# First layer's memory keys and values moved to other PSUM banks and steps

### What does this kernel compute?

```python
h = rms_norm(x, norm_mix_g[layer])
memn = rms_norm(mem, mem_norm_g[layer])
proj = h @ a_w_in[idx]
mix = hgrn2_mixer(proj[..., :-XA_WIDTH], lb_all[layer], a_o_norm_g[idx])
...
# memory_cross_attention(xq, memn, w_kv, q_g, k_g)
q = rms_norm(xq.reshape(B, T, XA_HEADS, XA_HEAD_DIM), q_g)
kv = memn @ w_kv
k = rms_norm(kv[..., :XA_WIDTH].reshape(B, M, XA_HEADS, XA_HEAD_DIM), k_g)
v = kv[..., XA_WIDTH:].reshape(B, M, XA_HEADS, XA_HEAD_DIM)
s = jnp.einsum('bthd,bmhd->bhtm', q, k).astype(jnp.float32) * (XA_HEAD_DIM ** -0.5)
p = jax.nn.softmax(s, axis=-1).astype(v.dtype)
...
x = x + jnp.concatenate([mix, xa], axis=-1) @ w_out
h2 = rms_norm(x, norm_mlp_g[layer])
x = x + squared_relu_mlp(h2, mlp_w_up[layer], mlp_w_down[layer])
```

### What was edited?

The memory's sum of squares and its keys and values go to the banks BA and BT. The keys are at the ends of steps 10 and 11, the values at the ends of steps 12 and 13, and each sum of squares of the keys comes one step after its keys. ScalarE copies the raw keys out of PSUM (`kv_raw_act`), and VectorE scales them from there. The square of the memory is made in two halves, its eight products with the gain and the norm two a step in steps 6 to 9. The weight tiles of the values come one head later in the order of loads.

```diff
@@ -387,7 +387,9 @@
                     W["kv", l] = wkv()
                 qv.append(win(h * 512 + 256))
                 if (l, h) == (0, 2):
-                    W["kv", l] = wkv()
+                    kv = wkv(range(2))
+                if (l, h) == (0, 3):
+                    W["kv", l] = kv + wkv(range(2, 4))
             W["fg", l], W["qv", l] = fg, qv
         elif KINDS[l] == 1:
             W["kvs", l] = win(0)
@@ -570,7 +572,8 @@
 
     def kv_bufs(l, hp=0):
         if l == 0:
-            return (mx(5, 0, [8, 256], F32), mx(7, 0, [8, 256], BF16), mx(5, 0, [2, 256], F32), mx(5, 2048, [2, 256], BF16))
+            return (mx(5, 0, [8, 256], F32), mx(7, 0, [8, 256], BF16), mx(5, 2048 * hp, [2, 256], F32),
+                    mx(5, 2048 + 1024 * hp, [2, 256], BF16))
         return (sc(16384, [8, 256], F32), sc(24576, [8, 256], BF16), mx(2, 2048 * hp, [2, 256], F32),
                 mx(3, 1024 * hp, [2, 256], BF16))
 
@@ -580,14 +583,23 @@
             sp.wait_ge(*h_ready(l - 1, 1, 3))
         sp.e.dma_start(out=mf, in_=mem_d.rearrange("k p t -> p k t")).then_inc(*up("memx", l, 16))
 
-    def kv_memn_dve(dve, l):
+    def kv_raw(hp):
+        return mx(6, 2048 * hp, [2, 256], F32)
+
+    def kv_raw_act(act, hp):
+        act.wait_ge(*at("pe_kvk", (0, hp)))
+        act.e.activation(kv_raw(hp), ps[:, kv_bank[0, hp][0], :].rearrange("p (a b) -> p a b", a=2), AF.Copy).then_inc(
+            *up("kvraw", (0, hp)))
+
+    def kv_memn_dve(dve, l, cs=range(8)):
         mf, memn, _, _ = kv_bufs(l)
         dve.wait_ge(*at("memx", l))
         if l == 0:
             dve.wait_ge(*at("rmem", 0))
-        dve.e.tensor_scalar(small[:, 2:3], V("xak%d" % l), V("xaq%d" % l), 128.0 ** -0.5, ALU.mult, ALU.mult).then_inc(
-            *up("kgain", l))
-        for c in range(8):
+        if 0 in cs:
+            dve.e.tensor_scalar(small[:, 2:3], V("xak%d" % l), V("xaq%d" % l), 128.0 ** -0.5, ALU.mult, ALU.mult).then_inc(
+                *up("kgain", l))
+        for c in cs:
             dve.e.scalar_tensor_tensor(memn[:, c, :], mf[:, c, :], V("nmem%d" % l, c), rmem[:], ALU.mult, ALU.mult).then_inc(
                 *up("memn", (l, c)))
 
@@ -595,7 +607,7 @@
         _, memn, _, ksq = kv_bufs(l, hp)
         wi = W["kv", l][hp]
         wt = wtile(wi)
-        pe.wait_ge(*hold(b, "kxa", (l, hp)))
+        pe.wait_ge(*hold(b, "kxa" if l > 0 else "kvraw", (l, hp)))
         pe.wait_ge(*at("memn", (l, 7)))
         pe.wait_ge(*landed(wi))
         for hh in range(2):
@@ -623,8 +635,6 @@
     def kv_rs_act(act, l, hp):
         _, _, krs, _ = kv_bufs(l, hp)
         act.wait_ge(*at("pe_kvs", (l, hp)))
-        if l == 0 and hp > 0:
-            act.wait_ge(*at("kxa", (l, hp - 1)))
         act.e.activation(krs, ps[:, kv_bank[l, hp][1], :].rearrange("p (a b) -> p a b", a=2), AF.Ln, bias=CC(C_EPSR),
                          scale=1.0 / 128).then_inc(*up("kvLn", (l, hp)))
         act.wait_ge(*at("kvLn", (l, hp)))
@@ -637,7 +647,12 @@
         dve.wait_ge(*at("kgain", l))
         if l > 0:
             dve.wait_ge(*at("pe_xPV", (l - 1, 15)))
-        dve.e.scalar_tensor_tensor(kxa[:, 2 * hp:2 * hp + 2, :], ps[:, b, :].rearrange("p (a b) -> p a b", a=2),
+        if l == 0:
+            dve.wait_ge(*at("kvraw", (l, hp)))
+            raw = kv_raw(hp)
+        else:
+            raw = ps[:, b, :].rearrange("p (a b) -> p a b", a=2)
+        dve.e.scalar_tensor_tensor(kxa[:, 2 * hp:2 * hp + 2, :], raw,
                                    small[:, 2:3], krs, ALU.mult, ALU.mult).then_inc(*up("kxa", (l, hp)))
 
     def kv_values_pe(pe, l, vp, b):
@@ -659,15 +674,15 @@
         act.e.activation(vxa[:, :, vp * 256:(vp + 1) * 256], ps[:, b, :].rearrange("p (a b) -> p a b", a=2),
                          AF.Copy).then_inc(*up("vxa", (l, vp)))
 
-    def rmem_act_sq(act):
+    def rmem_act_sq(act, p):
         mf, sq, _, _ = kv_bufs(0)
         act.wait_ge(*at("memx", 0))
-        act.e.activation(sq, mf, AF.Square).then_inc(*up("memsq", 0))
+        act.e.activation(sq[:, 4 * p:4 * p + 4, :], mf[:, 4 * p:4 * p + 4, :], AF.Square).then_inc(*up("memsq", p))
 
     def rmem_pe(pe, b):
         _, sq, _, _ = kv_bufs(0)
         pe.wait_ge(*hold(b, "rmemLn", 0))
-        pe.wait_ge(*at("memsq", 0))
+        pe.wait_ge(*at("memsq", 1))
         acc(pe, ps[:, b, 0:256], [(onesb, sq[:, c, :]) for c in range(8)]).then_inc(*up("pe_rmem", 0))
 
     def rmem_act(act, b):
@@ -1182,13 +1197,13 @@
                 kv_ones_pe(pe, l, 0)
                 kv_ones_pe(pe, l, 1)
             if l == 0 and i == 5:
-                rmem_pe(pe, BG_)
-            if l == 0 and 8 <= i < 12:
-                if i < 10:
-                    kv_keys_pe(pe, 0, i - 8, BG_, BF_)
-                    kv_ones_pe(pe, 0, i - 8)
-                else:
-                    kv_values_pe(pe, 0, i - 10, BG_)
+                rmem_pe(pe, BA_)
+            if l == 0 and i in (11, 12):
+                kv_ones_pe(pe, 0, i - 11)
+            if l == 0 and i in (10, 11):
+                kv_keys_pe(pe, 0, i - 10, BA_, BT_)
+            if l == 0 and i in (12, 13):
+                kv_values_pe(pe, 0, i - 12, BA_)
 
     def hg_o_pe(pe, l, k):
         H = hg_H(k)
@@ -1203,6 +1218,15 @@
 
     def hg_act(act, l):
         for i in range(NU + 3):
+            if l == 0 and i == 6:
+                rmem_act(act, BA_)
+            if l == 0 and i in (11, 12):
+                kv_sq_act(act, 0, i - 11)
+                kv_raw_act(act, i - 11)
+            if l == 0 and i in (13, 14):
+                kv_values_act(act, 0, i - 13)
+            if l == 0 and i in (12, 13):
+                kv_rs_act(act, 0, i - 12)
             if i >= 3:
                 k = i - 3
                 act.wait_ge(*at("pe_hO", (l, k)))
@@ -1265,16 +1289,8 @@
                     kv_values_act(act, l, n)
                 for n in range(2):
                     kv_rs_act(act, l, n)
-            if l == 0 and i == 4:
-                rmem_act_sq(act)
-            if l == 0 and i == 5:
-                rmem_act(act, BG_)
-            if l == 0 and 8 <= i < 12:
-                if i < 10:
-                    kv_sq_act(act, 0, i - 8)
-                    kv_rs_act(act, 0, i - 8)
-                else:
-                    kv_values_act(act, 0, i - 10)
+            if l == 0 and i in (3, 4):
+                rmem_act_sq(act, i - 3)
 
     def hg_dve(dve, l):
         idx = KINDS[:l].count(0)
@@ -1356,10 +1372,10 @@
                                            ALU.mult).then_inc(*up("hsgt", (l, i)))
             if l == 0 and i < 3:
                 nm_h_dve(dve, 0, 0, i + 1, range(4, 8))
-            if l == 0 and i == 7:
-                kv_memn_dve(dve, 0)
-            if l == 0 and 8 <= i < 10:
-                kv_keys_dve(dve, 0, i - 8)
+            if l == 0 and 6 <= i < 10:
+                kv_memn_dve(dve, 0, range(2 * (i - 6), 2 * (i - 6) + 2))
+            if l == 0 and i in (12, 13):
+                kv_keys_dve(dve, 0, i - 12)
             for u in {NU: (0, 1), NU + 1: (2, 3, 4), NU + 2: (5, 6, 7)}.get(i, ()):
                 opm_dve(dve, l, u)
 
```

More of the change, by code:

```diff
@@ L170 @@
 SHARED = {"lbexp": "start_act", "esink": "start_act",
-          "memsq": "kv_act", "rmemLn": "kv_act", "rmem": "kv_act", "kvsq": "kv_act", "kvLn": "kv_act", "kvrs": "kv_act",
+          "memsq": "kv_act", "rmemLn": "kv_act", "rmem": "kv_act", "kvsq": "kv_act", "kvraw": "kv_act", "kvLn": "kv_act", "kvrs": "kv_act",
           "hrr0": "fill_pool", "hS0": "fill_pool", "svone": "fill_pool", "u2pad": "fill_pool",
```

### What did one profiled run look like?

The page is one execution under the profiler, slowest core; times in us unless marked ns, Lnnn a source line. Parts: engine busy times, 40 slices in busy tenths (PEclk is TensorE's granted clock), DMA queues, the critical chain, the costliest instruction groups (busy, mean ns, idle before and its releaser), DMA issues.

```text
span 3436.9 us, 54682 instructions; the slowest of 8 cores (3428.9 to 3436.9 us)
## 1 busy us (share of the span) xinstructions
PE 3297.6 (96%) x18866; PEld 1608.3 (47%) x18866; DVE 1554.7 (45%) x2427; ACT 1773.9 (52%) x2757; POOL 830.8 (24%) x996
## 2 busy tenths in 40 slices
PE   6899999999999999999999979999999999999999
PEld 2566444444454444444445434444456564444444
DVE  5678453123567553222165564221178874621122
ACT  4678454432667455322557665224458884534422
POOL 3688221000232112000220001000058881200000
PEclk9999999999999999999999999999999999999999
DMA  6232123323251113333264603432332221233323
GB/s 149 36 45 32 25 31 56 37 37 44 32 62 14 19 25 52 41 37 37 31 95 108 127 1 45 54 38 37 43 50 36 28 32 25 31 42 38 38 37 111
DMA packets 260921, 160.04 MB, mean 47 GB/s; under 512 B 6832, under 2 KB 249776, under 8 KB 260656
## 3 DMA queue, kind: packets, MB, share of 16 engines
q0 software_dynamic: 226928, 116.24, 27.4%
q1 hardware_dynamic: 33728, 40.31, 3.7%
HBM read 255.98 MB, written 16.78 MB: 79 GB/s over the span
## 4 chain that ended last, share of the span: by engine, by line
PE 88%; DVE 6%; issue 3%; ACT 2%; DMA 1%; POOL 0%; DVEq 0%; ACTq 0%; SPq 0%; POOLq 0%
PE ps L437 84%; PE ps L543 1%; DVE scr L1331 1%; PE ps L1562 1%; DVE hT L563 1%; PE ps L1569 1%; DVE scr L1355 1%; DMA wslot<-win 0%; DVE scr L1338 0%; DVE mixT L1350 0%; DVE scr L2048 0%; PE ps L1148 0%; DMA wslot<-wup 0%; PE ps L447 0%; DMA xT<-x 0%
## 5 line engine op out<-in xcount | busy, mean ns | idle before, releaser
L437 PE MATMUL ps<-hT,wslot 128*128 128x512 bf16 x6880 | 1536.6, 380 | 11.4 <-DVE scr L1355 6.4
L437 PE MATMUL ps<-mixT,wslot 128*128 128x512 bf16 (+1 forms) x4576 | 1063.8, 381 | 35.1 <-ACT mixT L2032 11.5
L437 PEld LDWEIGHTS ps<-hT,wslot 128*128 128x128 bf16 x6880 | 665.4, 98 | 798.6 <-issue 23.8
L927 DVE TENSOR_TENSOR xT<-ps,xT 128x512 f32<-128x512 f32 x512 | 353.9, 691 | 1218.6 <-PE ps L437 1216.7
L908 ACT ACTIVATE scr<-ps 128x512 f32<-128x512 f32 x512 | 304.7, 595 | 869.9 <-PE ps L437 868.2
L437 PEld LDWEIGHTS ps<-mixT,wslot 128*128 128x128 bf16 x4576 | 448.0, 98 | 581.5 <-issue 58.1
L437 PE MATMUL ps<-scr,wslot 128*128 128x512 bf16 (+1 forms) x1120 | 274.1, 370 | 0.0
L910 ACT ACTIVATE mixT<-scr 128x512 bf16<-128x512 f32 x384 | 242.0, 630 | 35.9 <-ACT scr L908 1.1
L424 POOL DMA_DIRECT2D wslot<-wdn x64 | 56.2, 878 | 788.6 <-PE ps L437 788.6
L424 POOL DMA_DIRECT2D wslot<-wup x64 | 56.5, 883 | 693.4 <-PE ps L437 693.4
L437 PEld LDWEIGHTS ps<-scr,wslot 128*128 128x128 bf16 x1120 | 109.3, 98 | 122.5
(11 more groups left out here) (168 smaller groups left out, 3340.5 us busy)
## 6 DMA issues: line engine op xcount, KB each, us to landing
wslot<-wup POOLq DMA_DIRECT2D x64, 512.0 KB, 6.2
wslot<-wdn POOLq DMA_DIRECT2D x64, 512.0 KB, 5.7
wslot<-win POOLq DMA_DIRECT2D x53, 512.0 KB, 6.1
wslot<-wout POOLq DMA_DIRECT2D x23, 512.0 KB, 5.8
xT<-x SPq DMA_DIRECT2D x8, 1024.0 KB, 20.3
wslot<-wkv POOLq DMA_DIRECT2D x16, 512.0 KB, 7.0
y<-xT SPq DMA_DIRECT2D x6, 1024.0 KB, 4.2
ud<-scr SPq DMA_DIRECT2D x8, 512.0 KB, 6.7
```

What stands on the lines that cost most here:

```text
L437: ins = pe.e.matmul(out, a, b, start=i == 0, stop=i == len(pairs) - 1)
L927: dve.e.tensor_tensor(xT[:, o, gs(g)], ps[:, mlp_bank["dn", l, hp, o, g], :], xT[:, o, gs(g)], ALU.add).then_inc(*up("dnadd", (l, hp, o, g)))
```

### How fast was the old version?

| | |
|---|---|
| median of 3 runs | 3437.58 us (3435.65 to 3438.8) |
| profiled execution | 3438.4 us, span of the slowest core 3436.9 us |
| PE busy | 3297.6 us (96%) |
| DVE, ACT, POOL busy | 45%, 52%, 24% |
| PE busy from 120 to 160 us | 29.56 of 40 us |
| PE busy from 200 to 360 us | 156.53 of 160 us |
| chain that ended last | PE 88%, DVE 6%, issue 3%, ACT 2% |

### What did the forecast say?

TensorE was taken to bound the kernel where the change acts: 18.8 us of waits less 1.2 (products), 2 (tiles) and 0.5 (square's halves) is 15.1 us, giving 3423 us, range 3418 to 3431.

### Did it help?

About level: a run takes 0.4% less time than it did.

The changed kernel takes 3423.11 us (median of 5, 3422.47 to 3423.58) against 3437.55 us before (3435.65 to 3438.8): 14.4 us less, a ratio of 0.996 (95% interval 0.9949 to 0.9971).

A forecast was written before the change was run, and what follows sets the result against it.

The forecast's parts named there:

- The waits that go: Layer 0's recurrence, steps carrying the memory's norm, keys and values: nearly all 18.8 us of TensorE's waits expected to go.
- GpSimd's product: TensorE's 1.1 us wait on GpSimd's product, just behind the extra matmuls' waits in layer 0, counted to the same disturbance.
- It reaches the end: TensorE's 18.8 us of waits in layer 0 lie on the chain that sets the end; TensorE is busy before and behind.
- The products with the gain and the norm, two a step: New cost in four steps: two memory products take 0.84 us, leaving an estimated 0.3 us a step, 1.2 in all.
- The square's halves: ScalarE's long square made TensorE wait 0.9 us; its halves may keep about half, 0.5 us in the sum.
- copies of the raw keys: ScalarE's two copies start while TensorE is in the next F projection, and should hide.
- The value tiles: Last two weight tiles, asked for about 8.4 us ahead, land in 7.0: perhaps 0.5 to 1.5 us each, 2 summed.
- the strongest way to lose the gain: Two late tiles, asked for behind GpSimd's products, land a whole step later; TensorE waits some 8 us each: about 3439 us.

### Why was the prediction right?

The prediction was 3423 us, within 3418 to 3431; 3423.11 was measured. The mechanism was right. That the number was hit to 0.1 us is luck: some of its terms had the wrong size, in both directions, and on the core where they can be added up they give 13.5 us in place of the 15.1 forecast.

**The waits that go: right, and the main cause.** It said that nearly all 18.8 us of TensorE's waits around the memory's products would go, since the products no longer share the banks of the F and G projections. The main cause of the gain is G's bank: before, TensorE stood 10.4 us in five waits until VectorE's gate product had emptied it. These are the lines of one step of the kernel before (start, duration, instructions):

```profile
125.97 0.60 ACT L1225 ACTIVATE scr<-ps 128x512 bf16<-128x512 bf16 x1 [2.54 <-PE ps L1148]
125.98 0.69 DVE L1315 TENSOR_TENSOR scr<-ps,cstb 128x512 bf16<-128x512 f32 x1
...
130.84 0.74 DVE L1355 SCALAR_TENSOR_TENSOR scr<-ps,vec,mixT 128x512 bf16<-128x512 f32 x1
...
131.93 1.91 PE L437 MATMUL ps<-mixT,wslot 128*128 128x256 bf16 x16 [2.32 <-DVE scr L1355]
```

The banks of the transposes (L1225) and scores (L1315) were read out by 126.7 us, G's bank (L1355) only by 131.6 us, and the first keys waited for it. In the changed kernel none of the waits for the gate product, the squared keys, their logarithm, the long square or GpSimd's product is left. The bank's share is shown by experiment: with the sum of squares, keys and values put back into G's bank, and all the rest of the change kept, the five waits for the gate product returned with 10.1 us on most cores, the mean span over the cores rose by 10.4 us, and the kernel took 3433.1 us. (In that run the first keys and values also ran at the lower clock, 2.7 us on the mean of the cores, and most of the 3.5 us that the late value tile costs was gone, so the rise is not the five waits alone.) So about 10 us of the gain come from the bank, net; all the rest of the change together is worth some 3.5 us of that mean. The sums of squares one step later (3.6 us of waits before) and the halves of the square were not tried alone; that their waits went is seen in the trace, their share is not shown by a run.

**GpSimd's product: it went, but by another way.** The prediction counted the wait of 1.1 us on GpSimd's product to the same disturbance. In the kernel before it stands right behind two loads that GpSimd issues in one step (1.81 us from 187.74 us). With the values two steps later in the changed kernel it came back twice, 2.1 us in all, both times behind such a pair of loads, where no keys or values lengthen the step. So by the traces it hangs on where the loads fall and not on the banks.

**It reaches the end.** The waits lie on the chain. A projection late in the drain of the recurrence starts at 374.85 us on the slowest core before (core 4) and at 359.98 us on that core after: 14.9 of the 15.7 us by which this core's span fell. About 1.0 us of the 14.9 was there ahead of the change.

**The products with the gain and the norm, two a step: right.** It estimated 1.2 us; three waits of 0.46 us were measured, 1.4 us. With the eight products in one block again TensorE waited 2.8 us, and the mean span over the cores was 1.2 us longer.

**The square's halves: too dear.** About half of 0.9 us was kept for them; ScalarE's halves cost TensorE no wait. Its copies of the raw keys cost none either, as predicted.

**The value tiles: the term that failed.** The prediction took 7.0 us, the median from issue to landing over the whole kernel, and left 0.5 to 1.5 us for each of the two tiles. The second cost nothing, the first 0.2 to 5.0 us, over 3.5 us on the four slowest cores. GpSimd issues it in the same step right behind another tile, so two transfers are under way together, and on some cores they are slow. From 157 us on core 3 moved 100 GB/s and had the tile 12.1 us after the issue, while core 1 moved 172 GB/s and had it after 7.8 us. The kernel before had shown it: on its core 4 two projection tiles issued together at 175 us took 8.0 and 10.5 us, single loads 5.9 to 6.5 us. A median over a whole kernel says little of two loads at once. The Trainium skill, in HBM Reference (Specifications), says that the two NeuronCores of a domain share its bandwidth. That could fit the uneven rates of the cores, but the rates here are far under the share that it gives, about 358 GB/s for each. No run loaded one core by itself, so the cause of the slow landing stays open.

**The lower clock: not in the sum, on either side.** Behind the tile's wait TensorE's granted clock was 0.54 on core 3, and the first values took 3.0 to 3.4 us in place of 1.91 on the four slowest cores: 1.1 to 1.5 us. Before the change the clock had fallen behind the second keys too. On core 4 it was 0.72 from 150 to 156 us, and the projections and the output there lost about 1.7 us:

```profile
150.00:156.00 6.00, 5.75 (x25) 2.86 (x26) 3.20 (x4) 1.33 (x3) 3.56 (x4) 0.72 0.30 41
```

(The clock is the third number from the end.) The two nearly cancel. The Trainium skill, in TensorE: Matmul & The Clock Gate (HAM oscillation), describes a wait for a DMA that lets the clock fall so that the next tile starts cold. The trace agrees on these four cores, but on core 2 the values ran at 1.91 us after 3.08 us of waiting for the same tile.

**The sum, on core 4.** The waits counted by the prediction went from 18.8 us to 5.5 us (4.1 for the tile, 1.4 for the products), 13.3 us less; the slow values take 1.5 us of that and the slow stretch of before gives 1.7 back: 13.5 us. Between a query projection of step 3 and the late projection above, 13.9 us were saved (374.85 - 78.78 less 359.98 - 77.81); 0.4 us are not accounted for. The prediction reached 15.1 us because it made the tiles about 2 us too cheap; the halves of the square, half a microsecond too dear, made up for a part of that.

**That the tiles could turn the result: right in kind.** It named late tiles as the strongest way to lose the gain, but saw it in the values' tiles alone. With the two tiles back in their old order, and the rest of the change kept, TensorE waited 9.2 to 11.8 us, by core, for head 3's first projection tile and 1.7 to 4.9 us for its second, and the kernel took 3435.2 to 3440.1 us, no faster than before. With the values two steps later in the changed kernel, the wait for their tile disappeared on all cores, new waits of 2.4 us came in, and the kernel took 3420.4 us.

### What carries over to other kernels?

Extra work in a pipelined loop should borrow a bank whose last reader has long finished, not the one that is read last in the step: the same matmuls at the same ends of steps differ here by 10 us. Work moved to later steps moves the ends of its weight tiles, and with them the start of other loads: follow each slot to the tile that inherits it before settling on a place. Price a load that comes together with another by such a pair in the trace, on the slowest core, and not by the median of the page.

### What was not expected of the hardware?

The same 512 KB tile, issued within 2.5 us of each other on the eight cores (152.8 to 155.3 us), landed after 7.4 us on core 6 and 12.1 us on core 3. The order of the eight cores' spans follows that one wait, and they lie 10 us apart; but in the kernel before, without such a wait, they lay 8 us apart too.

An idle TensorE does not always lose only the wait. With the sum of squares, keys and values back in G's bank, the first keys came after 2.44 to 2.46 us of waiting and ran at 3.38 to 3.50 us on all eight cores (granted clock 0.58 from 145 to 149 us on core 0). On core 2 of the changed kernel the values came after 3.08 us of waiting and ran at 1.91 us (granted clock 1.00 from 164 to 166 us). So the length of the last wait alone does not tell at which level of the clock the next products run.
